# Transposing the pool branch's columns through DRAM and VectorE instead of TensorE, in a two-layer encoder trunk

**Profile.** The page is one execution under the profiler, slowest core; times in us unless marked ns, Lnnn a source line. Parts: engine busy times, 40 slices in busy tenths (PEclk is TensorE's granted clock), DMA queues, the critical chain, the costliest instruction groups (busy, mean ns, idle before and its releaser), DMA issues.

```text
span 3051.2 us, 53089 instructions
## 1 busy us (share of the span) xinstructions
PE 3002.1 (98%) x17860; PEld 2129.1 (70%) x17860; DVE 1440.2 (47%) x4206; ACT 569.3 (19%) x1810; POOL 1089.8 (36%) x1370
## 2 busy tenths in 40 slices
PE   9999999999999999999999999999999999999998
PEld 4445545554899999888744555545458999998787
DVE  5677777766322222221166777777762222221211
ACT  2222222222111111101122222222221111111101
POOL 1233223223255555422213233233323555543322
PEclk9999999999999999999999999999999999999999
DMA  9767776764698999999966767776647989999996
GB/s 336 288 236 262 273 252 237 279 218 174 229 300 293 326 326 331 345 348 347 338 241 246 260 233 269 269 241 249 240 151 256 297 298 321 326 317 352 351 351 217
DMA packets 270051, 856.29 MB, mean 281 GB/s; under 512 B 70704, under 2 KB 138288, under 8 KB 210864
## 3 DMA queue, kind: packets, MB, share of 16 engines
q1 hardware_dynamic: 201344, 733.80, 64.5%
q0 software_dynamic: 46112, 77.70, 10.9%
q10 hardware_dynamic: 22320, 41.33, 4.5%
HBM read 738.61 MB, written 115.22 MB: 280 GB/s over the span
## 4 chain that ended last, share of the span: by engine, by line
PE 86%; DVE 7%; DVEq 2%; issue 2%; DMA 1%; ACT 1%; another core or an unknown queue 1%; SPq 0%; ACTq 0%; POOL 0%; POOLq 0%
PE bank L2202 31%; PE bank L1885 18%; PE bank L1950 12%; PE bank L2242 9%; PE bank L2232 7%; PE bank L1784 1%; PE bank L1856 1%; DVE arena L1274 1%; PE bank L2131 1%; PE bank L2092 1%; PE bank L2049 1%; DMA wt<-arena 1%; PE bank L1961 1%; ACT arena L1016 1%
## 5 line engine op out<-in xcount | busy, mean ns | idle before, releaser
L2202 PEld LDWEIGHTS bank<-arena,wts 128*128 128x128 f32 x8192 | 988.3, 191 | 26.8 <-issue 23.6
L2202 PE MATMUL bank<-arena,wts 128*128 128x128 f32 (+7 forms) x8192 | 999.5, 283 | 5.7 <-issue 4.9
L1885 PE MATMUL bank<-wts 128*128 128x512 f32 x1056 | 471.5, 598 | 2.2 <-DVE wts L1284 1.8
L1759 DVE TENSOR_TENSOR arena<-arena,bank 128x128 f32<-128x128 f32 (+6 forms) x64 | 19.2, 299 | 927.5 <-ACT arena L1166 916.2
L1950 PE MATMUL bank<-wts,arena 128*128 128x512 f32 x1024 | 453.7, 595 | 1.1 <-ACT arena L1097 1.1
L1885 PEld LDWEIGHTS bank<-wts 128*128 128x128 f32 x1056 | 194.9, 190 | 230.6 <-issue 218.1
L851 POOL DMA_INDIRECT arena<-hrows,arena x288 | 288.5, 1002 | 167.3 <-issue 157.5
L1950 PEld LDWEIGHTS bank<-wts,arena 128*128 128x128 f32 x1024 | 189.4, 190 | 215.5 <-issue 213.7
L741 POOL TENSOR_TENSOR arena<-arena 128x256 f32<-128x256 f32 x32 | 24.8, 775 | 832.8 <-DVEq L1494 832.8
L877 POOL DMA_INDIRECT out<-arena x176 | 275.3, 1564 | 54.0 <-issue 53.4
L2242 PE MATMUL bank<-arena,wts 128*128 128x135 f32 (+6 forms) x2176 | 280.1, 289 | 0.0
(11 more groups left out here) (281 smaller groups left out, 3058.2 us busy)
## 6 DMA issues: line engine op xcount, KB each, us to landing
wts<-in_w_gate SPq DMA_DIRECT2D x128, 1024.0 KB
wts<-in_w_up SPq DMA_DIRECT2D x128, 1024.0 KB
wts<-in_w_down SPq DMA_DIRECT2D x128, 1024.0 KB
wts<-wt SPq DMA_DIRECT2D x96, 1024.0 KB, 5.8
wts<-in_w_in SPq DMA_DIRECT2D x88, 1024.0 KB, 7.5
qkr_rows<-arena ACTq DMA_DIRECT2D x30, 640.0 KB, 3.2
arena<-qkr_rows ACTq DMA_DIRECT2D x120, 160.0 KB
hrows<-arena SPq DMA_DIRECT2D x36, 512.0 KB, 3.4
```

The lines of the kernel that those rows point to most:

```text
L1885: i = mm(bIP[j in (1, 3, 6)][:, :], own[:, d], ring[k % SLOTS][:, d], start=(d == 0 and j in (0, 1, 3)), stop=(d == 3), skip_group_check=True)
L2202: return mm(gu_at(f, k, w), lhs, xT[:, d, 0:w], start=start, stop=(d == DC - 1), skip_group_check=True)
```

**Starting point.**

- median of 3 runs: 3056.49 us (3054.71 to 3057.81)
- the profiled execution, its time: 3053.01 us
- its span: 3051.2 us
- PE busy: 3002.1 us, 98%
- DVE busy: 1440.2 us, 47%
- ACT busy: 569.3 us, 19%
- POOL busy: 1089.8 us, 36%
- granted clock of TensorE: 0.998

**Task.**

```python
def multiscale_pool(u, pool_w, pool_scale):
    uf = u.astype(jnp.float32)
    cs = jnp.cumsum(uf, axis=1)
    t1 = jnp.arange(1, s + 1, dtype=jnp.float32)[None, :, None]
    for gi, w in enumerate(POOL_WINDOWS):                 # (2, 4, 8, 16)
        sl = slice(gi * POOL_GROUP_DIM, (gi + 1) * POOL_GROUP_DIM)
        c = cs[..., sl]
        shifted = jnp.pad(c, ((0, 0), (w, 0), (0, 0)))[:, :s]
        mean = (c - shifted) / jnp.minimum(t1, float(w))
        outs.append(mean - uf[..., sl])
    y = jnp.einsum('bsgc,gce->bsge', d, pool_w.astype(jnp.float32)).reshape(b, s, POOL_WIDTH)
    return (y * pool_scale.astype(jnp.float32)).astype(u.dtype)

def reference(...):
    for l in range(DEPTH):
        h = rms_norm(x, norm_mix[l])
        proj = jnp.einsum('bsd,de->bse', h, w_in[l])
        q_a, k_a, v_a, u_b, q_c, k_c, v_c, g_c = jnp.split(proj, IN_SPLITS, axis=-1)
        y_a = sliding_window_sink_attention(q_a, k_a, v_a, q_norm[l], k_norm[l], sinks[l])
        y_b = multiscale_pool(u_b, pool_w[l], pool_scale[l])
        y_c = retention(q_c, k_c, v_c, g_c, pos)
        x = x + jnp.einsum('bse,ed->bsd', jnp.concatenate([y_a, y_b, y_c], axis=-1), w_out[l])
        x = x + moe_ffn(rms_norm(x, norm_ffn[l]), router_w, router_b, w_gate[l], w_up[l], w_down[l])
```

**Patch.** The two transposes on TensorE and ScalarE's copy are removed. ScalarE's queue stores the 256 columns of the tile to DRAM behind the loads of q, k and the rotated rows, waits for the store, and loads them in pieces of 32 columns; VectorE turns them with one transpose of 128x256 behind `qkr_turn`, at the end of the step, straight into `uT`. GpSimd's pooling of tile s waits for that, and so runs at the start of step s + 1; it copies the last 16 columns of `uT` ahead for the next tile after the pooling. The pool's columns of `w_in` are reordered on the host so that the pieces fit the partitions. In tiles 0 and 15 the store and the load have places of their own.

```diff
--- before.py
+++ after.py
@@ -144,6 +144,12 @@
     return np.ascontiguousarray(a.reshape(DEPTH, P, DC, 4, 512).transpose(0, 3, 1, 2, 4)).reshape(DEPTH, 4, P, DC * 512)
 
 
+def pooled_by_pieces(a):
+
+    u = a[:, :, U0:U0 + UW].reshape(DEPTH, D, 2, 4, 32).swapaxes(2, 3).reshape(DEPTH, D, UW)
+    return np.concatenate([a[:, :, :U0], u, a[:, :, U0 + UW:]], 2)
+
+
 def by_chunks(a):
 
     return a.reshape(a.shape[:-1] + (4, DC, 32)).swapaxes(-3, -2).reshape(a.shape)
@@ -173,6 +179,7 @@
     table = nc.dram_tensor("table", (NE * STRIDE, 2), I32).ap()
     wt = nc.dram_tensor("wt", (8 * P, 2048), F32).ap()
     qkr_rows = [nc.dram_tensor(f"qkr_rows{b}", (P, QKR), F32).ap() for b in range(2)]
+    u_rows = nc.dram_tensor("u_rows", (P, UW), F32).ap()
     hpieces, opieces = (t.rearrange("t (a c) -> (t a) c", a=4) for t in (hrows, out))
     ohalves = out.rearrange("t (k c) -> (t k) c", k=2)
 
@@ -272,7 +279,8 @@
         made[0] = arena[:, probs_at:probs_at + 2048]
         v0w = [part("mix", 128) for _ in range(2)]
         dT = [part("mix", 256).rearrange("p (j n) -> p j n", j=2) for _ in range(2)]
-        raw_uT, uT, sums, sums2 = (part("mix", 2 * (P + n)).rearrange("p (j n) -> p j n", j=2) for n in (0, 16, 16, 16))
+        u_pieces = part("mix", UW)
+        uT, sums, sums2 = (part("mix", 2 * (P + 16)).rearrange("p (j n) -> p j n", j=2) for _ in range(3))
         logits4 = part("mix", P)
         state = [part("mix", 128).rearrange("p (j e) -> p j e", j=2) for _ in range(2)]
         kv = part("mix", 128).rearrange("p (j e) -> p j e", j=2)
@@ -330,7 +338,7 @@
         pe_ykv, kvd_read, ysq_ready, z_ready = sem("pe_ykv"), sem("kvd_read"), sem("ysq_ready"), sem("z_ready")
         tanh_gate, silu_ready, yc_ready = sem("tanh_gate"), sem("silu_ready"), sem("yc_ready")
         pe_pT, pT_ready, maps_ready, pe_fold, fold_ready = sem("pe_pT"), sem("pT_ready"), sem("maps_ready"), sem("pe_fold"), sem("fold_ready")
-        pe_uT, uT_ready, pool_ready = sem("pe_uT"), sem("uT_ready"), sem("pool_ready")
+        u_stored, u_in, u_free, uT_ready, pool_ready = sem("u_stored"), sem("u_in"), sem("u_free"), sem("uT_ready"), sem("pool_ready")
         pe_ycT, ycT_ready, pe_pv, attn_ready = sem("pe_ycT"), sem("ycT_ready"), sem("pe_pv"), sem("attn_ready")
         vw_ready = sem("vw_ready")
         pe_oproj, x_new = sem("pe_oproj"), sem("x_new")
@@ -772,14 +780,10 @@
                         e.tensor_copy(v0w[o][64:128, :], rows_of(s)[64:128, V0:V0 + KVW]).then_inc(vw_ready, 1)
                         e.drain()
 
-                        if isinstance(s, int) and s == 0:
-                            e.memset(uT[:, :, 0:16], 0.0)
-                        else:
-                            e.tensor_copy(uT[:, :, 0:16], uT[:, :, P:P + 16])
-                        e.drain()
+                        if s == 0:
+                            e.memset(uT[:, :, 0:16], 0.0).then_inc(u_free, 1)
+                            e.drain()
                         wait_alone(e, uT_ready, t0 + 1)
-                        e.tensor_copy(uT[:, :, 16:], raw_uT)
-                        e.drain()
                         e.tensor_tensor(sums[:, :, 1:], uT[:, :, 1:], uT[:, :, 0:P + 15], ALU.add)
                         e.drain()
                         e.tensor_tensor(sums2[:, :, 3:], sums[:, :, 3:], sums[:, :, 1:P + 14], ALU.add)
@@ -798,6 +802,9 @@
                         e.drain()
                         e.tensor_tensor(dT[b], dT[b], uT[:, :, 16:], ALU.subtract).then_inc(pool_ready, 1)
                         e.drain()
+                        if s < TILES - 1:
+                            e.tensor_copy(uT[:, :, 0:16], uT[:, :, P:P + 16]).then_inc(u_free, 1)
+                            e.drain()
                     if isinstance(s, int) and s == 1:
                         wait_alone(e, table_clear, (l + 1) * 16)
                     if s == TILES:
@@ -969,6 +976,20 @@
                             e.dma_start(qkr_pieces[32 * k:32 * k + 32, :].rearrange("p (g c) -> p g c", g=4),
                                         qkr_rows[b][:, k * (QKR // 4):(k + 1) * (QKR // 4)].rearrange("(g s) c -> s g c", g=4)).then_inc(qkr_in, 16)
 
+                    def u_out():
+
+                        wait_columns(lambda on, n: wait_alone(e, on, n), l, s, 1)
+                        if t0 > 0:
+                            wait_alone(e, uT_ready, t0)
+                        e.dma_start(u_rows, rows_of(s)[:, U0:U0 + UW]).then_inc(u_stored, 16)
+
+                    def u_back():
+
+                        wait_alone(e, u_stored, (t0 + 1) * 16)
+                        for k in range(4):
+                            e.dma_start(u_pieces[32 * k:32 * k + 32, :].rearrange("p (g c) -> p g c", g=4),
+                                        u_rows[:, k * (UW // 4):(k + 1) * (UW // 4)].rearrange("(g s) c -> s g c", g=4)).then_inc(u_in, 16)
+
                     if s == 0:
                         sumsq_first()
                         whole_columns(0, 0)
@@ -983,8 +1004,10 @@
                         for j in range(2):
                             folded(j)
                         qkr_back()
+                        u_out()
                         whole_columns(1, 2)
                         sumsq_front(3)
+                        u_back()
                         whole_columns(1, 3)
                     if s == 1:
                         for k, n in enumerate((2, 3, 3)):
@@ -1020,15 +1043,6 @@
                             sumsq_front(s + 3)
                     if s == 1:
                         whole_columns(2, 1)
-                    def u_in():
-
-                        if s > 0:
-                            e.wait_ge(pool_ready, t0)
-                        e.wait_ge(pe_uT, t0 + 1)
-                        for k in range(2):
-                            i = a(raw_uT[:, k], bC[:, P * k:P * k + P], ACT.Copy)
-                        i.then_inc(uT_ready, 1)
-
                     if s in (TILES - 2, TILES - 1):
                         whole_columns(TILES - 1, 2 * (s - TILES + 2))
                     def router_in():
@@ -1067,15 +1081,13 @@
                         a(by_column[1].rearrange("p (d a i) -> p a d i", a=4, d=DC), own.rearrange("p (a d i) -> p a d i", a=4, d=DC),
                           ACT.Copy, scale=stat[:, 5:6]).then_inc(columns_ready, 1)
                         a(hq, own, ACT.Copy, scale=stat[:, 5:6]).then_inc(h2n_ready, 1)
-                    if front and s >= LATE:
-                        u_in()
+                    if s == TILES - 1:
+                        u_out()
                     if back:
                         e.wait_ge(pe_ykv, t0)
                         for k in range(2):
                             a(ysq[:, k], (bE, bF)[k][:, 256:384].rearrange("p (h e) -> p h e", h=2), ACT.Square)
                         e.drain().then_inc(ysq_ready, 1)
-                    if front and s < LATE:
-                        u_in()
                     if tail and back and s != TILES:
                         router()
                     if s == 1:
@@ -1332,6 +1348,14 @@
                     v.tensor_scalar(kTr[:, :, :, r], kTr[:, :, :, r], qgs[:, 0:1], None, ALU.mult)
                     v.transpose(rT.rearrange("p j (g s) -> p g j s", g=4), of_token[:, :, 6:10])
                     e.drain().then_inc(qkr_turned, 1)
+
+                def u_turn(t):
+
+                    e.wait_ge(u_in, (l * TILES + t + 1) * 64)
+                    e.wait_ge(u_free, l * TILES + t + 1)
+                    v.transpose(uT[:, :, 16:].rearrange("p j (g s) -> p g j s", g=4),
+                                u_pieces.rearrange("p (g j c) -> p g j c", g=4, j=2))
+                    e.drain().then_inc(uT_ready, 1)
 
                 def h2n_of(s, factor):
 
@@ -1409,6 +1433,7 @@
                         e.wait_ge(made_stored[1], (l + 1) * 48)
                         qkr_turn(0)
                         hT_of(3)
+                        u_turn(0)
                     if s == 1:
                         for k, n in enumerate((2, 3, 3)):
                             e.wait_ge(made_stored[k], (l + 1) * n * 16)
@@ -1511,12 +1536,15 @@
                         place(l, s, b)
                     if s > 0 and s + 3 < TILES:
                         turn_of(s + 3)
+                    if s == TILES - 1:
+                        u_turn(s)
                     if back and s < TILES - 1:
                         add_x(s, o, 0)
                         if s == TILES - 2:
                             choose()
                         add_x(s, o, 1)
                         qkr_turn(s)
+                        u_turn(s)
                         if s % 2 and s < 12:
                             add_blocks(s)
                         if s + 1 >= LATE:
@@ -1906,17 +1934,6 @@
                             i = mm(bB[32 * a:32 * a + 32, 256:260], const("fold"), xss, start=True, stop=True)
                         i.then_inc(pe_sumsq, 1)
 
-                    def u_turn():
-
```

(18 more changed lines are left out.)

**Outcome.** Change in run time: +1.3%.

The changed kernel takes 3096.36 us (median of 6 runs, 3088.07 to 3100.62) against 3056.90 us (6 runs, 3054.71 to 3059.87) before. The ratio is 1.0127, 95% interval 1.0113 to 1.0141: slower by 39 us. The forecast was 3054.0 us within 3046 to 3064, "about the same".

The account below looks back on a forecast made before the run. The prediction took TensorE to set the pace where the change acts. About 9 us saved there less 6.6 us given back by VectorE's transpose made -2.4 us: 3054.0 us, range 3046 to 3064.

Parts of the forecast that it names:

- GpSimd's pooling, 5 us, moves behind that, and has until the next step's projection about 27 us later: free: GpSimd's 5 us pooling, moved behind VectorE's new transpose, was to cost nothing, with about 27 us until the next projection.
- VectorE's new transpose: Behind the rotated rows' transpose on VectorE: 0.55 us exposed in each of 12 steps with add_blocks ahead, 6.6 us given back.
- The saving on TensorE: Two transposes removed from TensorE's chain in each of 32 tiles, 0.23 to 0.26 us each tile: 7.4 to 8.3 us saved.
- The 1.4 us: Step 1 of each layer: TensorE's 0.69 us wait for ScalarE's copy of the columns disappears, 1.4 us more saved.
- The DRAM trip should just fit: Pieces stored and loaded by ScalarE's queue should land near 349.5 us, ahead of VectorE's transposes ending at 350.35 us.
- The strongest way to the other side: Pieces land about 1 us too late for VectorE, exposed in perhaps half of 26 steps: 3068 us; slower overall given 0.21.

**Why the prediction was wrong.**

**The step that failed: "GpSimd's pooling, 5 us, moves behind that, and has until the next step's projection about 27 us later: free".** The deadline was judged, the neighbour was not. The pooling did meet its deadline: nothing waits for its last instruction in the changed kernel's trace. But the change moves its 5 us from the end of a step, under the last projection, to the start of the next one, and there VectorE runs without a gap towards the addition that frees a bank for TensorE's products. Beside the pooling VectorE's additions of 128x512 took 1.15 and 0.98 us instead of 0.69 us, and a step behind the block additions grew from 45.21 to 47.08 us. With the pooling alone put late in the kernel before, and nothing else changed, the kernel lost 26.7 us and such a step 1.5 us. With the pooling's arithmetic left out of both kernels they were 15.6 us apart instead of 39. The main cause of the slowdown is thus the collision of GpSimd's pooling with VectorE on the stretch that TensorE waits for: some 24 of 39 us (the two figures are from different chips), with what TensorE's clock lost behind it.

How the two engines collide can be read from the ends of the instructions in the changed kernel. GpSimd's first ends at 316.64 (315.52 + 1.12), VectorE's, begun at 316.04, at 317.19; GpSimd's next, begun at 316.79, at 317.71; VectorE's next, begun at 317.27, at 318.25. Each ends 0.52 to 0.55 us behind the other's end, so that they ran by turns and not side by side. An instruction of VectorE over 11 columns, with one input, 0.17 us alone, took 0.74 us when it began 0.01 us behind one of GpSimd with 0.73 us. The Trainium skill, "SBUF — State Buffer", section "SBUF: two separate sides", says that VectorE and GpSimd share one pair of ports as an exclusive lock, taken for a whole instruction, and that VectorE's instructions with two SBUF inputs are among those that need it. By that rule the loser waits for the other's end, and the trace agrees. VectorE's reduction of 128x640, with one input, kept its 0.82 us, also as that page has it.

**VectorE's new transpose, forecast as 0.55 us in 12 steps (6.6 us), was about right.** Alone in the kernel before, it cost 0.52 us in most steps behind the block additions, nothing in the steps after them, and 7.7 us in all. In its trace the last steps of layer 0, which the forecast left out, were 1.2 us longer, and step 2 of layer 0 was 2.8 us longer in its trace, with the clock granted at 0.97 instead of 1.00.

**The saving on TensorE, forecast as 7.4 to 8.3 us with 1.4 us more for a wait in step 1, was right in kind and too large.** A step without block additions ahead fell by 0.17 to 0.18 us (45.10 to 44.92), not by 0.23 to 0.26. And TensorE only gains where it is the one that others wait for: in the 12 steps in which it waits for VectorE the 0.18 us is a small discount on what it loses. The 1.4 us were 0.69 us in step 1 of each layer, where TensorE no longer waits for ScalarE's copy; in layer 0 they were lost in a longer step 1.

**"The DRAM trip should just fit" held in 28 of 32 tiles.** VectorE's transpose found its pieces late 4 times of 32, 6.0 us in all, once by only 0.19 us:

```profile
L1356 DVE STREAM_TRANSPOSE arena<-arena x32: 445/445/446, 83.6 to 2294.6; 128x256 f32<-128x256 f32 x32
its engine sat idle before it (us, times) until:
  DMA arena<-u_rows: 6.0, 4
```

(one line's view of the changed kernel: times in ns as least, median, most, then what ended the idle time ahead of it). One of the three others stands behind the end of step 1 of layer 0 (2.13 us), two stand late in layer 1:

```profile
2128.87 0.45 DVE L1356 STREAM_TRANSPOSE arena<-arena 128x256 f32<-128x256 f32 x1 [1.68 <-DMA arena<-u_rows]
...
2140.15 8.83 PE L1913 MATMUL bank<-wts 128*128 128x512 f32 x16 [3.29 <-DVE arena L1300]
...
2265.25 0.45 DVE L1356 STREAM_TRANSPOSE arena<-arena 128x256 f32<-128x256 f32 x1 [2.05 <-DMA arena<-u_rows]
...
2276.18 0.65 PE L1978 MATMUL bank<-wts,par 128*32 128x128 f32 x16 [3.40 <-DVEq L1409]
```

Behind them TensorE stopped 3.29 and 3.40 us, where it stops 1.89 us behind the block additions of step 5 and 1.46 us in the same place of layer 0. In step 1 of layer 0 the rotated rows' store takes 8.55 us (8.16 us before the change; the median of all is 3.5 us, 3.2 us before), and the pool's store, load and turn come one behind the other at the end of that chain. The chain of waits of the changed kernel there:

```profile
108.91 8.55 DMA qkr_rows<-arena
...
119.51 4.88 DMA u_rows<-arena
...
125.87 2.54 DMA arena<-u_rows
```

Step 1, taken to ScalarE's sum of squares, ended at 126.37 us instead of 120.58, since ScalarE issued that load first. With the pooling left out it still ended at 125.29 us, 4.8 us later than in the kernel before without pooling. How much of this the kernel keeps was not isolated. At the end of step 2 the changed kernel was 7.8 us behind, without the pooling 6.9 us, with the pool's store put ahead of the other loads 5.8 us, while the pooling put late alone gave 7.6 us and the additional transpose alone 3.2 us: the causes do not add up there.

**The last steps of a layer were not looked at.** Step 14 to 16 gave 12.4 us of loss over the two layers. The forecast was made from the middle steps, where VectorE has slack in every second step. In step 14 of layer 0 it has next to none: before the change TensorE already waited 0.70 us for the probabilities. The transpose alone cost 0.58 us there and the late pooling alone 0.76 us, but the change 3.95 us. Most of the difference goes with TensorE's clock. These are 5 us windows of the changed kernel in step 14 (window, its length, busy time of PE, PEld, DVE, ACT and POOL, granted clock, DMA share, GB/s):

```profile
690.00:695.00 5.00, 3.54 (x16) 1.32 (x18) 4.42 (x10) 1.56 (x9) 2.49 (x4) 1.00 1.03 342
695.00:700.00 5.00, 4.23 (x42) 3.70 (x35) 3.23 (x11) 2.72 (x14) 0.00 (x0) 0.69 0.71 295
700.00:705.00 5.00, 5.00 (x10) 2.11 (x8) 3.88 (x14) 1.09 (x2) 1.73 (x3) 0.62 0.02 5
```

TensorE was busy for 3.54 of 5 us, waiting for VectorE, and then the clock was granted at 0.69 and 0.62 in the mean. The eight transposes of the probabilities fell into it:

```profile
698.28 1.97 PE L1812 MATMUL bank<-cst,arena 128*128 128x128 f32 x8 [0.50 <-DVE arena L1491]
```

Before the change the same eight took 1.09 us in this step. Lost clock is (0.31 + 0.38) x 5 = 3.4 us here. The Trainium skill, "TensorE: Matmul & The Clock Gate", section "What's actually happening", says that the gate knows half rate, 1.2 GHz, and full rate, 2.4 GHz, and goes by how busy TensorE has been; 1.97 against 1.09 us fits the lower level. So a wait on TensorE can cost more than its own length. It need not: with the pooling held back in the changed kernel TensorE was busy for only 3.22 of 5 us in the same place, and the clock was granted at 1.00 there and in the 5 us behind.

How much of the 39 us is clock in all was not isolated by a run. The granted clock fell from 0.998 to 0.992 over the span, which is an estimated 19 us more of lost clock between two traces that are 44.5 us apart; not all of it is time lost, as TensorE was idle for a part of it.

**The strongest way to the other side was the wrong one.** The forecast named pieces that land late, with 3068 us. The direction would have been right, but such pieces were late in 3 places that count and not in 13, and the time was 28 us short. The loss could have been suspected from the trace before: GpSimd was idle over VectorE's whole stretch, and in its new place it was not. That trace also shows the two engines slowing each other, where VectorE multiplies beside GpSimd:

```profile
683.94 0.92 POOL L741 TENSOR_TENSOR arena<-arena 128x256 f32<-128x256 f32 x1 [21.80 <-DVEq L1494]
684.19 0.82 DVE L1319 TENSOR_TENSOR arena<-arena,stat 128x128 f32<-128x128 f32 x1
```

The product at line 1319 takes 0.28 us in the median of its 48 instructions of this form, and 0.82 us here.

**What stays open.** Holding the pooling until VectorE had the maxima of the next step brought the changed kernel from 39 to 20 us behind, not to 15: the collision then fell on VectorE's product of the probabilities and the last steps stayed long. TensorE also waited 1.21 us for GpSimd itself in one of those. No place for the pooling without a collision was tried. Storing the pool's columns ahead of the other loads ended step 1 of layer 0 4.7 us earlier in its trace and left no piece late, but showed no gain in total (36.5 us behind, against 39, on another chip and with overlapping intervals). With one trace of each kernel, how much the places of a lower clock vary from run to run is not known.

**What to carry to other kernels.**

When a change delays the input of work on an engine with spare time, ask not only whether that work still meets its deadline but beside which instructions it now runs; here moving 5 us of GpSimd work beside VectorE's critical additions cost 26.7 us with no work added anywhere. Test such a move alone first: one added wait in the old kernel shows it. And price a change in the first and last steps of a pipeline as well as in the middle ones: 4 of some 30 intervals held 12 of 44 us.

**What the runs showed of the hardware.**

- VectorE and GpSimd, both reading and writing SBUF with float32 additions, did not share: 0.69 us became 1.15 us, GpSimd's 0.66 us became 1.12 us, and their ends alternate. A transpose of 128x1024 on VectorE (1.25 us) and a reduction of 128x640 (0.82 us) kept their length beside GpSimd.
- It reaches the shortest instructions, and one with a single input: a TENSOR_SCALAR over 11 columns took 0.74 us instead of 0.17 us beside one GpSimd instruction of 0.73 us.
- The effects of the single changes on a step behind the block additions nearly added up (1.52 + 0.52 - 0.18 = 1.86 us against 1.87; without the pooling 0.34 against 0.46); in step 14, where the granted clock fell to 0.62 over 5 us, they did not (0.58 + 0.76 against 3.95).
- TensorE's clock fell around short waits for another engine: over step 2 of layer 0 it was granted at 1.00 before and at 0.93 after, over the whole span at 0.998 and 0.992. The same eight transposes took 1.09 us at the full clock and 1.97 us at the lower one.
